# First tile of an adaLN HGRN2 block: forget products by pairs of modulation pieces, a later gate bias load, another ScalarE order

### What does this kernel compute?

```
mod = silu(c) @ w_ada + b_ada        # shift, scale, gate for two sub-layers
u = rmsnorm(h) * (1 + scale_a) + shift_a
q, f, v, g, p = split(u @ w_in)      # four times 512, and 512 of pooling
o_rec  = gated linear recurrence over chunks of 32 tokens (q, f, v), per-head rmsnorm, * silu(g)
o_pool = causal means of 2, 4, 8, 16 tokens minus the token, per-group map
h = h + gate_a * (concat(o_rec, o_pool) @ w_out)
u = rmsnorm(h) * (1 + scale_m) + shift_m
h = h + gate_m * (relu(u @ w_up)**2 @ w_down)
out = rmsnorm(h)
```

### What does the change do?

It has three parts, all in the first tile.

1. w_ada's pieces are taken in pairs of a shift and a scale piece, (0, 4), (1, 5), (2, 6), (3, 7), and loaded in this order, with w_in's forget pieces 2 and 3 between the second and the third pair. Their columns go to bank 3. Behind each pair VectorE adds the bias for its 16 columns and makes its part of A1 (`mod_first`), and both engines evict the two channel blocks that the pair belongs to (ScalarE for pairs 0 and 2, VectorE for 1 and 3). TensorE adds the products of these two blocks to the forget logits of heads 0 to 2 (`f_first`), each time after the columns of the following pair; head 3 follows as a whole, since its bank 3 holds the columns.
2. SP's load of the gate bias waits for g's second head (`proj["g", 0, 1]`) instead of w_ada's sixth piece.
3. On ScalarE the first two sums of squares of tile 1, their `rstd` and key eviction 2 stand ahead of the silus of g instead of behind them.

```diff
+            def f_first(p):
+                if p % 2 == 0:
+                    w.wait_ge(mod_a, mod_a[1, 0, 2 * p + 1])
+                else:
+                    w.wait_ge(mod_d, mod_d[1, 0, 2 * p + 1])
+                for h in range(3):
+                    n = piece("win", 0, 2 + h // 2)
+                    for k in (2 * p, 2 * p + 1):
+                        i = e.matmul(pb[f_bank(0, h)][:], lhsT=W8(n, k, (h % 2) * 128, 128), rhs=row(uc(0), k), start=k == 0, stop=k == 7,
+                                     skip_group_check=True)
+                    if p == 3:
+                        i.then_inc(proj.mark("f", 0, h), 1)
+                        release[n] = (proj, ("f", 0, h))
...
-            mod_cols(0, 0)
-            mod_cols(1, 0)
+            mod_cols(0, 3)
+            mod_cols(4, 3)
             w.wait_ge(small_l["idn"], 16)
             norm_tr(1, 0)
-            for i in range(2, 8):
-                mod_cols(i, 0)
-            for h in range(4):
-                f_(0, h)
+            for p in range(1, 4):
+                w.wait_ge(set_d, set_d["m0", p - 1])
+                mod_cols(p, 3)
+                mod_cols(4 + p, 3)
+                f_first(p - 1)
+            f_first(3)
+            f_(0, 3)
...
             ev_key(0, 1)
+            sumsq(1, 1, 0)
+            sumsq(1, 1, 1)
+            rstd(1, 1, 0)
+            ev_key(0, 2)
             for h in range(4):
                 silu_(0, "g", h)
-            sumsq(1, 1, 0)
-            ev_key(0, 2)
-            sumsq(1, 1, 1)
-            rstd(1, 1, 0)
             ev_key(0, 3)
...
+            def mod_first(p):
+                both = [[32, 2], [4, 2], [1, 4]]
+                w.wait_ge(adap, adap[4 + p])
+                tt_(V(modT, p * 8, both), V(pb[3], p * 8, both), V(bada, p * 2, [[8, 2], [1, 2], [0, 4]]), ALU.add).then_inc(
+                    set_d.mark("m0", p), 1)
+                w.wait_ge(set_d, set_d["m0", p])
+                Ap = V(A1, p * 8, [[4, 2], [1, 4]])
+                ts_(Ap, V(modT, 32 + p * 8, [[4, 2], [1, 4]]), 1.0, None, ALU.add, None).then_inc(set_d.mark("A1", p, 0), 1)
+                w.wait_ge(set_d, set_d["A1", p, 0])
+                tt_(Ap, Ap, V(nmw, p * 2, [[1, 2], [0, 4]]), ALU.mult).then_inc(set_d.mark("A1", p), 1)
+                w.wait_ge(set_d, set_d["A1", p])
+                if p % 2 == 0:
+                    return
+                w.wait_ge(trp, trp[1, 0, p])
+                for k in (2 * p, 2 * p + 1):
+                    ts_(row(uc(0), k), pbb(tr_bank(1, 0, p), k % 2 * 512, [[1, 512]]), V(A1, k * 4, [[1, 1]]), V(modT, k * 4, [[1, 1]]),
+                        ALU.mult, ALU.add).then_inc(mod_d.mark(1, 0, k), 1)
...
-            mod_add(0, 16, 0, "m0", 7)
-            mod_A("A1", A1, nmw, 8, "m0")
-            mod_(1, 0)
+            for p in range(4):
+                mod_first(p)
...
-            for i in range(8):
+            for i in (0, 4, 1, 5):
                 ada_(i)
             casts(0, 2)
+            for i in (2, 6, 3, 7):
+                ada_(i)
             small("scanm", scanm[:], scan_d.ap())
...
-            w.wait_ge(adap, adap[5])
+            w.wait_ge(proj, proj["g", 0, 1])
             small("bgb", gbc[0][:], bgate_d.ap()[0, 0:1, :].broadcast_to([128, D]))
```

More of the change, by code:

```diff
@@ L998, in mod_even @@
                 dst, Ax, sh = (uc(t), A1, 0) if which == 1 else (u2T, A2, 24)
-                w.wait_ge(set_d, set_d["A%d" % which])
                 for k in ks:
+                    w.wait_ge(set_d, set_d["A%d" % which, k // 2] if (which, t) == (1, 0) else set_d["A1", 3] if which == 1 else set_d["A2"])
                     w.wait_ge(trp, trp[which, t, k // 2])
@@ L1403, in mod_ @@
                     return
-                w.wait_ge(set_d, set_d["A%d" % which])
+                w.wait_ge(set_d, set_d["A1", 3] if which == 1 else set_d["A2"])
                 for k in (2, 3, 6, 7):
```

### What does the profiler show before the change?

How to read it: one execution, slowest core, us unless ns; L and a number is a source line. 1 busy time by engine, 2 the same in 40 slices (tenths; PEclk the granted TensorE clock), 3 DMA queues, 4 the chain that set the end, 5 groups by cost and what they waited for, 6 DMA issues and landing times.

```text
span 2839.4 us, 46959 instructions; the slowest of 8 cores (2812.1 to 2839.4 us)
## 1 busy us (share of the span) xinstructions
PE 2728.9 (96%) x15632; PEld 1322.9 (47%) x15632; DVE 1569.2 (55%) x3090; ACT 1469.7 (52%) x2577; POOL 452.2 (16%) x564
## 2 busy tenths in 40 slices
PE   4699899999999999999999999999999999999998
PEld 2354354454544445454444545444454544445443
DVE  3646455465665646566564656556465655656522
ACT  4645265473654637465463746546374554627341
POOL 2201014021110303011030301203030120303000
PEclk9788999999999999999999999999999999999999
DMA  9868889988656667564766757476565657666553
GB/s 176 144 134 146 182 191 231 216 220 250 218 181 214 211 181 242 159 230 169 213 215 178 249 153 232 169 221 206 179 234 172 217 183 228 201 178 215 158 181 107
DMA packets 267667, 552.64 MB, mean 195 GB/s; under 512 B 140444, under 2 KB 140700, under 8 KB 267432
## 3 DMA queue, kind: packets, MB, share of 16 engines
q1 hardware_dynamic: 223368, 390.52, 44.2%
q0 software_dynamic: 44064, 159.11, 23.4%
HBM read 525.63 MB, written 57.70 MB: 205 GB/s over the span
## 4 chain that ended last, share of the span: by engine, by line
PE 87%; DMA 6%; issue 3%; ACT 2%; DVE 2%; POOL 0%; ACTq 0%; DVEq 0%; SPq 0%; another core or an unknown queue 0%; POOLq 0%
PE pb L392 43%; PE pb L636 28%; PE pb L609 8%; PE pb L457 4%; DMA wsl<-w_down 3%; DMA hidT<-w_ada 1%; DMA wsl<-w_out 1%; PE pb L516 1%; PE pb L535 1%; ACT pb L943 1%; DMA wsl<-wout_s 1%; DMA wsl<-w_up 1%; PE pb L531 0%; PE pb L476 0%; PE pb L386 0%
## 5 line engine op out<-in xcount | busy, mean ns | idle before, releaser
L392 PE MATMUL pb<-u2T,wsl 128*128 128x512 bf16 x4192 | 958.3, 383 | 5.0 <-ACT u2T L1002 4.0
L636 PE MATMUL pb<-wsl,hidT 128*128 128x512 bf16 x4096 | 900.0, 380 | 9.7 <-DMA wsl<-w_down 9.1
L392 PEld LDWEIGHTS pb<-u2T,wsl 128*128 128x128 bf16 x4192 | 405.1, 98 | 482.0 <-issue 43.6
L636 PEld LDWEIGHTS pb<-wsl,hidT 128*128 128x128 bf16 x4096 | 397.9, 98 | 490.4 <-issue 24.2
L947 ACT ACTIVATE hidT<-pb 128x512 bf16<-128x512 f32 x512 | 302.0, 596 | 257.0 <-DVE pb L1223 232.3
L392 PE MATMUL pb<-ucT,wsl 128*128 128x512 bf16 x1888 | 428.4, 382 | 2.7 <-ACT vtok L911 2.7
L1219 DVE TENSOR_TENSOR pb<-pb,gbc 128x512 f32<-128x512 f32 x256 | 177.3, 697 | 377.9 <-PE pb L636 305.5
L1345 DVE SCALAR_TENSOR_TENSOR S<-S,decs,pb 128x128 f32<-128x128 f32 x1024 | 287.0, 343 | 59.0 <-PE pb L516 31.9
L1223 DVE TENSOR_SCALAR pb<-pb 128x512 f32<-128x512 f32 x256 | 178.0, 696 | 225.6 <-PE pb L392 225.5
L392 PEld LDWEIGHTS pb<-ucT,wsl 128*128 128x128 bf16 x1888 | 183.7, 98 | 217.8 <-issue 14.6
L1711 POOL DMA_DIRECT2D out<-xh x60 | 32.4, 542 | 1325.1 <-DVE xh L1421 1323.1
(11 more groups left out here) (184 smaller groups left out, 2420.1 us busy)
## 6 DMA issues: line engine op xcount, KB each, us to landing
wsl<-wup_s SPq DMA_DIRECT2D x216, 512.0 KB, 5.5
wsl<-wdn_s SPq DMA_DIRECT2D x216, 512.0 KB, 4.6
wsl<-win_s SPq DMA_DIRECT2D x140, 512.0 KB, 4.9
xh<-x POOLq DMA_DIRECT2D x64, 512.0 KB, 7.2
out<-xh POOLq DMA_DIRECT2D x60, 512.0 KB, 6.5
wsl<-wout_s SPq DMA_DIRECT2D x56, 512.0 KB, 3.9
wsl<-w_up POOLq DMA_DIRECT2D x40, 512.0 KB, 12.3
wsl<-w_down POOLq DMA_DIRECT2D x40, 512.0 KB, 15.1
```

What stands on the lines that cost most here:

```text
L392: i = e.matmul(pb[bank][:], lhsT=W8(n, k, off, 128), rhs=row(srcT, k), start=k == 0, stop=k == 7)
L636: i = e.matmul(pb[j][:], lhsT=V(hidT, k * TT + j * 128, [[1, 128]]), rhs=W4(n, k % 4), start=k == 0, stop=k == 31)
```

### How fast was the old version?

| | us |
|---|---|
| median of 3 runs | 2827.67 |
| lowest run | 2827.10 |
| the profiled execution, as timed | 2840.96 |
| its span on the slowest core (core 4) | 2839.4 |
| spans of the 8 cores | 2812.1 to 2839.4 |
| TensorE busy in the slowest core's span | 2728.9 (96%) |
| VectorE, ScalarE, GpSimd busy | 1569.2, 1469.7, 452.2 |

### Faster or slower?

Run time stayed within half a per cent, down by 0.17%.

| | before | after |
|---|---|---|
| median of 16 runs, us | 2827.21 | 2821.59 |
| ratio, 95% interval | 1 | 0.9983 (0.9975 to 0.9992) |
| span of the slowest profiled core | 2839.4 | 2820.7 |

The medians count three executions of 2971 to 3318 us after and four of 2893 to 3340 us before, the three with the cores of one die or of both at a lower granted clock (one die at 0.82 in the longest of them); the ratio leaves such executions out.

What follows compares the result with a forecast made beforehand. TensorE is busy nine tenths or more almost throughout; the entry is bound by GpSimd's transfers to 63 us, later by ScalarE. Gains of 2.7 and 3.25, say 6.0, off the 2827.7 median gave 2821.7 us; range 2813 to 2836.

Steps and rivals of the forecast that it cites:

- The sum: Whole kernel: 2.7 us from the transfer stream plus 3.25 from ScalarE's order, say 6.0 us, everything behind 94 us following.
- Part 1, the bias: Transfer stream up to 63 us: holding back the gate bias load gains 2.7 us, between readings of 1.6 and 3.4.
- where both meet: Start of the v products near 60.3 us, with TensorE done at 60.0 and the sixth w_in piece landing at 60.2.
- Part 2, the pieces: Forget products ahead of v: 52 large ones instead of 64 behind the last w_ada piece; brings little alone, keeps TensorE with the stream.
- The eight slow products of the working: TensorE behind the last w_ada piece: 8 products at 0.44 us each, then 44 at 0.22, ending at 60.0.
- The cover: Third pair's six forget products, 2.6 us on TensorE, hide VectorE's add, scale and evictions of the fourth pair.
- Part 3, ScalarE: ScalarE from the fourth silu of g to the first state copy: 5.00 us instead of 8.25, a gain of 3.25.
- The condition: Sums, rstd, key eviction 2, silu table and three silus fit ahead of the fourth g product, with 0.2 us to spare.
- Rival (a): One gain at the entry goes missing, through late x rows or key transpose, or longer slow products: gain 3 us, 2825; chance 0.13.
- Rival (b): Granted clock at 0.81 for a stretch on the slowest core, as in the profiled run: 2835 us; chance 0.20.
- Rival (c): No core has the stretch at the lower granted clock: 2816.8 us; chance 0.12.
- Rival (d): Later waits for w_down, w_up and w_out, up to 490 us, give the gain back: gain near 0, 2828; chance 0.05.

Runs made afterwards that it cites:

- bias late: Kernel before with one edit, SP's gate bias load waiting for g's second head; v products at 61.0 us on the mean of the cores, 62.9 before.
- pieces only: Changed kernel with the gate bias load back in the stream and ScalarE's old order; v products at 63.7 us on the mean, 62.9 before.
- fillers: Changed kernel plus 12 extra 384-column products while TensorE waits for the last w_ada piece; v products at 60.3 us on the mean, 60.2 without.

### Why was the prediction right, point by point?

- **The sum.** 6.0 forecast; the entry's lead is 5.9 us at the first state copy and 6.3 at the gate products, the time 4.8 (2.3 to 7.1), 2821.6 against 2821.7. That everything behind 94 us keeps the whole lead is not borne out: the mean over cores has 3.9 and 4.3 us of it at the end. In the slowest core the three ratios (0.9983, 0.9983, 0.9980, 4.8 to 5.7 us) can't tell this from 6.3, and the agreement of the median with the forecast to 0.1 us is in part luck.
- **Part 1, the bias.** The gain at v, 2.7, was measured as 2.7, but it was composed differently. The stream saves 2.7 (landing of the sixth w_in piece, bias late against before) to 3.4 (changed kernel against pieces only), so 2.7 was a fair size. With the old forget products only 1.9 of it reaches v, since TensorE becomes the later one. The step that missed is that v starts "where both meet": on seven of eight cores after the change, v waits for TensorE and not for the stream, 0.82 us behind the landing on the mean.
- **Part 2, the pieces.** "This part alone brings little" did not go far enough: alone it costs 0.8, together with the others it gives 0.8 at v and 1.2 at the gate products. I had given it nothing in the sum. The last w_ada piece came at 45.97 on the core shown (46.2 forecast), and the twelve products behind it took 4.40 us. The eight slow products of the working were 6 to 14, depending on the core, in the changed kernel's three profiles. The cover that I named for VectorE's work on the fourth pair was real, as the fillers showed by taking it away.
- **Part 3, ScalarE.** 3.25 forecast, 3.2 alone and with the rest, counted from v. The condition held: no silu waited for its product. "The first state product moves by about 7 us" was 8.3 between the two slowest cores (91.20 to 82.94), of which 3.8 is v's; behind v it is 4.5, against 4.3 forecast.
- **Rival (a)** did not come whole: no wait for rows of x. Its second condition, products slow for longer, came on the cores with 9 to 14 of them, and is in the 0.82 us above.
- **Rival (b)**, which had 0.20, rested on the clock of one execution. None of the eleven later profiles, among them three of the changed kernel, has the stretch at 0.81, and the 13 us between the first profile and the median were that execution's own. The Trainium skill ("TensorE: Matmul & The Clock Gate", Part 1) states that a whole die goes to 13/16 of the clock once three of its cores run dense matmuls, and stays there while the load lasts. The profiles don't agree: from 132 to 280 us the later ones have 0.98 to 1.00 on every core, and the first had 0.81 on two cores of each die for some 160 us. Only the longest execution named with the result comes near it.
- **Rival (c)** priced a spared run at 2816.8 by core 3 of that execution; the spared runs are the normal ones, and this price was 5 us too low.
- **Rival (d)**, the gain given back in later waits, did not come as priced: some 2 of the 6.3 us are missing at the end, not all. The waits for w_out, w_down and their stored copies add up to 17.1, 19.3 and 17.5 us in the changed kernel's profiles and 16.3 on the four spared cores of the first, which fits a part of the 2 us; four cores of one execution are too few to show it.

### What carries over to other kernels?

When two limits lie close together, cost each edit against both: a load taken out of the stream gave 1.9 of its 2.7 us until the products behind the last piece were shortened too, and that shortening alone cost time. When a limit moves from one engine to another, look at how far a start lies behind the landing that it needs, and not at the start alone: the start scatters with the landing. Look in an in-order engine's program for work that is early or late without need around a wait, and check its condition against the next releaser: three microseconds came from moving two sums of squares and one table load past four silus. And before you speed up instructions that look slow, see what they cover. Where the slowest core is drawn by chance, compare the mean over cores too.

### What did the runs show of the hardware?

- A 512 KB broadcast load from SP's queue, issued into a full stream of GpSimd's loads, landed after 10.9 us and put that stream back by 2.7 to 3.4 us, though it used 10.9% of the engines over 15 us, 1.6 us' worth. At its new place, beside x and w_out, it landed after 10.8 us, and from v's start to 280 us TensorE, VectorE and ScalarE waited for no transfer in the changed kernel.
- The tenth state update of the first tile starts 0.53 to 0.55 us behind the ninth in all kernels with the old VectorE program and 0.17 in all with the new one, on every core. The cause is not shown.
- Products of 512 columns that follow mostly idle time took 0.44 us each, and 0.22 to 0.24 after TensorE had been kept busy with fillers. The granted clock of core 4 goes with it: 0.50, the 1.2 GHz level, in the changed kernel, and 1.00, the 2.4 GHz level, with fillers. Busy time by stretches, core 4, after and with fillers (PEclk third from the end):

```profile
45.00:47.50 2.50, 1.34 (x18) 0.87 (x20) 0.35 (x2) 0.00 (x0) 0.47 (x1) 0.50 1.04 175
47.50:50.50 3.00, 3.00 (x8) 0.89 (x7) 1.16 (x3) 0.37 (x1) 3.00 (x7) 0.50 1.08 175
```

```profile
45.00:47.50 2.50, 2.35 (x21) 1.21 (x18) 0.00 (x0) 0.00 (x0) 0.00 (x0) 0.91 1.05 165
47.50:50.50 3.00, 1.78 (x21) 0.92 (x22) 1.44 (x5) 0.00 (x0) 1.80 (x4) 1.00 1.04 172
```

- The record of that clock does not show it on every core: in the first profile it reads 1.00 on core 4 from 46.5 to 48.0 us, where the seven products of the earlier trace rows took 0.44 us each. The trace holds no clock record of that core ahead of 49.7 us.
